# The first three v chunks in two column parts, and all later loads in one queue in order of use

**Trace summary.** How to read it: one execution, slowest core, us unless ns; L and a number is a source line. 1 busy time by engine, 2 the same in 40 slices (tenths; PEclk the granted TensorE clock), 3 DMA queues, 4 the chain that set the end, 5 groups by cost and what they waited for, 6 DMA issues and landing times.

```text
span 262.8 us, 4330 instructions; the slowest of 8 cores (261.5 to 262.8 us)
## 1 busy us (share of the span) xinstructions
PE 250.9 (95%) x1348; PEld 116.4 (44%) x1348; DVE 165.0 (63%) x273; ACT 96.9 (37%) x181; POOL 84.4 (32%) x107
## 2 busy tenths in 40 slices
PE   6969999999999999999999999999999999999990
PEld 2324555555545444444444444444444444444440
DVE  1652766667895844888857537888657327655475
ACT  2563333244246645342213462442134332222141
POOL 1379875002001398200001686000012980000011
PEclk9999999999999999999999999999999999999998
DMA  5999999999900795222203960222213300000025
GB/s 139 249 192 169 169 175 200 210 206 204 210 34 20 224 355 168 42 40 41 40 2 147 300 194 0 40 42 41 42 58 140 128 2 0 0 2 1 1 111 208
DMA packets 18184, 29.88 MB, mean 114 GB/s; under 512 B 10865, under 2 KB 12145, under 8 KB 17394
## 3 DMA queue, kind: packets, MB, share of 16 engines
q1 hardware_dynamic: 16290, 21.09, 27.0%
q0 software_dynamic: 1872, 8.52, 19.6%
HBM read 26.78 MB, written 9.24 MB: 137 GB/s over the span
## 4 chain that ended last, share of the span: by engine, by line
PE 82%; DMA 11%; DVE 2%; issue 1%; POOL 1%; SPq 1%; ACT 0%; DVEq 0%; POOLq 0%; ACTq 0%
PE pP L409 59%; PE pO L450 11%; PE pP L450 11%; DMA w_in_bf<-w_in 7%; DMA xt<-xp 4%; PE pW L419 1%; PE pT L382 1%; DVE xsb L688 0%; SPq L972 0%; POOL w_in_bf L871 0%; DVE xt L782 0%; DVE xt L774 0%; DVE sa L761 0%; DVEq L118 0%; ACT junk L548 0%
## 5 line engine op out<-in xcount | busy, mean ns | idle before, releaser
L409 PE MATMUL pP<-hT,w_in_bf 128*128 128x512 bf16 x768 | 171.8, 379 | 0.9 <-DVE hT L704 0.7
L409 PEld LDWEIGHTS pP<-hT,w_in_bf 128*128 128x128 bf16 x768 | 73.8, 98 | 87.3 <-issue 1.5
L536 ACT ACTIVATE junk<-xt 128x1025 bf16<-128x1025 f32 (+1 forms) x33 | 34.9, 1058 | 48.0 <-DVE xt L774 40.5
L881 POOL TENSOR_TENSOR rh<-ssh,neghalf 128x1 f32<-128x1 f32 (+1 forms) x17 | 9.3, 547 | 103.4 <-ACT junk L536 102.2
L614 ACT ACTIVATE A<-cu_ext,consts_sb 128x512 f32<-128x512 f32 x16 | 11.5, 722 | 49.2 <-DVE cu_ext L743 46.8
L881 POOL TENSOR_TENSOR rx<-ssx,neghalf 128x1 f32<-128x1 f32 (+1 forms) x17 | 9.9, 587 | 61.4 <-ACT junk L536 61.4
L450 PE MATMUL pP<-w_out_bf,mix 128*128 128x512 bf16 x128 | 29.3, 379 | 0.0
L450 PE MATMUL pO<-w_out_bf,mix 128*128 128x512 bf16 x128 | 29.1, 379 | 0.0
L790 DVE SCALAR_TENSOR_TENSOR xt<-xt,rh,fgb 128x1024 f32<-128x1024 f32 (+1 forms) x16 | 22.7, 1419 | 3.9 <-POOL rh L881 3.9
L911 POOL TENSOR_TENSOR s2buf<-v_ext 128x526 f32<-128x526 f32 (+3 forms) x16 | 22.9, 1432 | 2.0
L754 DVE SCALAR_TENSOR_TENSOR A<-cu_ext,consts_sb,A 128x512 f32<-128x512 f32 x16 | 12.0, 752 | 14.9 <-ACT A L614 14.9
(11 more groups left out here) (88 smaller groups left out, 189.2 us busy)
## 6 DMA issues: line engine op xcount, KB each, us to landing
xt<-xp SPq DMA_DIRECT2D x16, 512.0 KB, 6.0
yp<-xt SPq DMA_DIRECT2D x15, 512.0 KB, 2.9
w_in_bf<-w_in POOLq DMA_DIRECT2D x4, 1024.0 KB, 27.0
w_out_bf<-w_out POOLq DMA_DIRECT2D x2, 1024.0 KB, 34.7
w_in_bf<-w_in POOLq DMA_DIRECT2D x4, 256.0 KB, 8.1
w_in_bf<-w_in POOLq DMA_DIRECT2D x2, 512.0 KB, 11.2
fgb<-fg SPq DMA_DIRECT2D x1, 512.0 KB, 30.5
yp<-xt SPq DMA_DIRECT2D x2, 256.0 KB, 2.1
```

Source lines behind the costliest of these rows:

```text
L409: ins = t.matmul(bank[:, 0:n], lhsT=w_in[:, off + kc * width:off + kc * width + 128], rhs=hT_of(b)[:, kc, 0:n], start=(kc == 0), stop=(kc ...
L536: t.activation(out=junk[0:m, 0:D + 1], in_=with_eps(gs), func=AF.Square, scale=1.0 / ROOT_D, accum_out=dst[0:m, gs:gs + 1]).then_inc(a_sq. ...
L881: t.tensor_tensor(out=dst[0:m, gs:gs + 1], in0=src[0:m, gs:gs + 1], in1=neghalf[0:m, :], op=ALU.pow).then_inc(done.up(gs), 1)
```

**Old kernel.**

| what | value |
|---|---|
| time, median of 3 runs | 265.91 us (265.54 to 266.2) |
| profiled execution, span of its slowest core | 262.8 us (cores 261.5 to 262.8) |
| TensorE (PE) busy | 250.9 us, 95% |
| VectorE (DVE) busy | 165.0 us, 63% |
| ScalarE (ACT) busy | 96.9 us, 37% |
| GpSimd (POOL) busy | 84.4 us, 32% |
| chain that ended last | PE 82%, DMA 11%, DVE 2%, issue 1%, POOL 1% |
| DMA, first 12 of 40 slices of the span, tenths busy | 5 9 9 9 9 9 9 9 9 9 9 0 |

**Reference program.**

```python
h = rmsnorm(x) * norm_g                       # x: (tokens, 1024)
b, c, u, z_a, v, z_b = split(h @ w_in, ...)   # w_in: 1024 x 3072, six parts of 512 columns
y_a = b * conv3(c * u) * silu(z_a)            # causal, 3 taps per channel
# v in 4 groups of 128 channels, with trailing windows of 2, 4, 8 and 16 tokens
pooled = window_mean(v) - v
y_b = (pooled @ pool_w per group) * pool_scale * silu(z_b)
y = rmsnorm(x + concat(y_a, y_b) @ w_out) * final_g
```

**Modification.** Block 0's v chunks of groups 3, 2 and 1 are computed in two parts: columns 0 to 383 (tiles x0 to x2) and columns 384 to 511 (tile x3); the first such part stands ahead of tile 3's transposes. ScalarE copies both halves of tile 2, and VectorE normalises tile 3 without a copy of tile 2 ahead of it. The sample's v chunks and its transposes move behind block 0's v chunks. GpSimd asks for the first two weight pieces as soon as x0 has landed, ahead of `rstd` of x0. The piece of u, c, za and b for j = 0 (1024 KB) becomes two pieces. The loads of the sample state, x4 to x7 and `fgb` move from SyncE's queue to GpSimd's, and `w_out` moves up, so that all of them are issued behind the weight pieces (the state ahead of the last one) and ahead of the window sums. The sample's x is asked for when x3 has landed.

```diff
 W_PIECES = [[(COL_V + 128 * g, 128)] for g in GS_DOWN] + [[(COL_ZB + 256, 256)], [(COL_ZB, 256)]] + [
+    [(COL_U, 128), (COL_C, 128)], [(COL_ZA, 128), (COL_B, 128)]] + [
     [(COL_U + 128 * j, 128), (COL_C + 128 * j, 128), (COL_ZA + 128 * j, 128), (COL_B + 128 * j, 128)]
-    for j in range(4)]
+    for j in range(1, 4)]
...
         for b in range(4):
-            CHUNKS += [(x, "v", g) for x in GROUP[b] for g in GS_DOWN]
-            CHUNKS += [(x, "zb", g) for g in GS_DOWN for x in GROUP[b]]
+            CHUNKS += [(b, "v", g) for g in GS_DOWN]
+            for g in GS_DOWN:
+                CHUNKS += [(b, "zb", g)] + ([(S, "v", g), (S, "zb", g)] if b == 0 else [])
             for j in range(4):
...
                 pe.wait_ge(d_xs.sem, d_xs.n(gs))
-                if gs == 16:
-                    pe.wait_ge(d_ev.sem, d_ev.n(2))
                 pe.wait_ge(a_ev.sem, a_ev.n(gs) - 1)
...
                 ins.then_inc(pe_tr.up(gs), 1)
+
+            def evacuated(gs):
+
+                pe.wait_ge(a_ev.sem, a_ev.n(gs))
+                if gs in (0, 1, 3):
+                    pe.wait_ge(d_ev.sem, d_ev.n(gs))
+
+            def project_first(i, lo, hi):
+
+                c = (0, "v", i)
+                bank = pP[PLACE[c]]
+                if PLACE[c] < 2:
+                    pe.wait_ge(d_g.sem, d_g.n(PLACE[c]))
+                for gs in range(lo // 128, hi // 128):
+                    evacuated(gs)
+                piece, off, width = W_TABLE[COLS["v"] + 128 * i]
+                pe.wait_ge(m_w[piece], 16)
+                for kc in range(NKC):
+                    ins = t.matmul(bank[:, lo:hi], lhsT=w_in[:, off + kc * width:off + kc * width + 128],
+                                   rhs=hT[0][:, kc, lo:hi], start=(kc == 0), stop=(kc == NKC - 1))
+                if hi == 512:
+                    ins.then_inc(pe_ch.up(c), 1)
...
             keep_busy(4)
+            project_first(3, 0, 384)
             first_transposes(3)
-            for g in GS_DOWN:
-                project(0, "v", g)
-                if g == 1:
-                    transposes(16, 0)
-            for g in GS_DOWN:
-                project(S, "v", g)
+            project_first(2, 0, 384)
+            project_first(1, 0, 384)
+            for g in (3, 2, 1):
+                project_first(g, 384, 512)
+            project_first(0, 0, 512)
+            transposes(16, 0)
             for g in GS_DOWN:
                 project(0, "zb", g)
+                project(S, "v", g)
                 project(S, "zb", g)
...
+            def first_evacuate_2():
+
+                for h in range(2):
+                    act.wait_ge(pe_tr.sem, pe_tr.n((2, h)))
+                    t.activation(out=hT[0][:, 4 * h:4 * h + 4, 256:384], in_=first_bank(2, h),
+                                 func=AF.Copy).then_inc(a_ev.up((2, 0) if h == 0 else 2), 1)
+
             def evacuate(gs):
...
             first_evacuate(1)
-            first_evacuate(2)
+            first_evacuate_2()
             first_evacuate(3)
...
                 take_v(0, g)
-                if g == 1:
-                    evacuate(16)
-            for g in GS_DOWN:
-                take_v(S, g)
+            evacuate(16)
             for g in GS_DOWN:
                 take_zb(0, g)
+                take_v(S, g)
                 take_zb(S, g)
...
             first_normalise(0)
-            for gs in range(3):
-                first_normalise(gs + 1)
-                first_evacuate(gs)
+            first_normalise(1)
+            first_evacuate(0)
+            first_normalise(2)
+            first_evacuate(1)
+            first_normalise(3)
             first_evacuate(3)
...
+            def load_x(gs):
+                t.dma_start(out=xt[gs][:, :], in_=xp[gs * 128:(gs + 1) * 128, :]).then_inc(m_xq[gs - 4], 16)
+
             def rstd(kind, gs):
...
             pool.wait_ge(p_id.sem, p_id.n("half"))
+            pool.wait_ge(m_x[0], 16)
+            w_piece(0)
+            w_piece(1)
             rstd("x", 0)
-            w_piece(0)
-            rstd("x", 1)
-            w_piece(1)
-            rstd("x", 2)
             w_piece(2)
             w_piece(3)
+            rstd("x", 1)
+            w_piece(4)
+            rstd("x", 2)
+            w_piece(5)
             rstd("x", 3)
-            w_piece(4)
-            w_piece(5)
             w_piece(6)
+            w_piece(7)
             t.dma_start(out=pw[:].rearrange("p g d -> p (g d)"), in_=pw_d).then_inc(m_pw, 16)
+            w_piece(8)
             rstd("x", 16)
-            w_piece(7)
-            w_piece(8)
             w_piece(9)
+            t.dma_start(out=v_ext_s[:, :, 0:240], in_=sp_d).then_inc(m_sp, 16)
+            w_piece(10)
+            load_x(4)
+            load_x(5)
+            w_out_half(0)
+            w_out_half(1)
+            load_x(6)
+            load_x(7)
+            t.dma_start(out=fgb[:], in_=fg_d).then_inc(m_fg, 16)
             for g in GS_DOWN:
                 window_sums(0, g)
-            w_out_half(0)
-            w_out_half(1)
             for g in GS_DOWN:
...
             t.dma_start(out=gain_row, in_=ng_d).then_inc(m_g, 16)
-            for gs in (0, 1, 2, 3, 16):
+            for gs in range(4):
                 load_x(gs)
+            sp.wait_ge(m_x[3], 16)
+            load_x(16)
             t.dma_start(out=consts[:], in_=const_d).then_inc(m_const, 16)
-            t.dma_start(out=v_ext_s[:, :, 0:240], in_=sp_d).then_inc(m_sp, 16)
-            sp.wait_ge(m_w[6], 16)
-            load_x(4)
-            load_x(5)
-            sp.wait_ge(m_w[7], 16)
-            load_x(6)
-            load_x(7)
-            t.dma_start(out=fgb[:], in_=fg_d).then_inc(m_fg, 16)
             store_y(0)
...
             load_x(8)
```

More of the change, by code:

```diff
@@ L262, in build_program @@
         a_sq = Count(sem("a_sq"), SQ)
-        a_ev = Count(sem("a_ev"), SUBS[:9])
+        a_ev = Count(sem("a_ev"), [0, 1, (2, 0)] + SUBS[2:9])
         a_ch = Count(sem("a_ch"), [c for c in CHUNKS if c[1] in ("v", "zb", "u", "za")])
@@ L270, in build_program @@
         d_xs = Count(sem("d_xs"), HALVES + list(range(8, 16)))
-        d_ev = Count(sem("d_ev"), range(4))
+        d_ev = Count(sem("d_ev"), [0, 1, 3])
         d_ch = Count(sem("d_ch"), [c for c in CHUNKS if c[1] in ("c", "b")])
@@ L289, in build_program @@
         m_x = [sem(f"m_x{i}") for i in range(NXS)]
+        m_xq = [sem(f"m_xq{i}") for i in range(4, 8)]
         m_xs = sem("m_xs")
@@ L311, in x_landed @@
         def x_landed(gs):
-            return (m_xs, 16) if gs == 16 else (m_x[gs % NXS], 16 * (gs // NXS + 1))
+            if gs == 16:
+                return m_xs, 16
+            if gs in range(4, 8):
+                return m_xq[gs - 4], 16
+            return m_x[gs % NXS], 32 if gs in range(8, 12) else 16
         def out_bank(gs, h):
@@ L393, in project @@
                     pe.wait_ge(evac(was).sem, evac(was).n(was))
-                elif place < 2:
-                    pe.wait_ge(d_g.sem, d_g.n(place))
                 if kind == "v" and i < 2 and b in (1, 2, 3):
@@ L404, in project @@
                             continue
-                        pe.wait_ge(a_ev.sem, a_ev.n(gs))
-                        if gs < 4:
-                            pe.wait_ge(d_ev.sem, d_ev.n(gs))
+                        evacuated(gs)
                 for kc in range(NKC):
@@ L444, in out_matmul @@
                     else:
+                        pe.wait_ge(a_ev.sem, a_ev.n(3))
                         pe.wait_ge(d_ev.sem, d_ev.n(3))
```

**Effect.** The kernel now needs 2.0% more time.

The changed kernel took 271.52 us (median), the kernel before 265.95: ratio 1.0201, 95% interval 1.0161 to 1.0242, so 5.6 us slower.

What follows compares the result with a forecast made beforehand. The prediction took TensorE to bound the kernel from its first v chunk at 18.61 us. GpSimd's delay of 3.9 to 5.9 us, less 2.9 of slack, left 1 to 3: 265.9 + 1.7 = 267.6 us, range 264.8 to 269.6.

Steps and rivals of the forecast that it cites:

- ten issues in place of three: GpSimd between tile 16's rstd and the first window sum: seven more issues of 0.55 us, 3.9 us more.
- the sample's tile 16: Sample's x, asked for only when x3 is there: its rstd estimated 1 to 2 us later.
- 2.9 us of slack: VectorE before chunk b of j=0: pool_out and times_c could end at 38.4, against b's old start at 41.49.
- the early start: TensorE, first v part ahead of tile 3's transposes: 0.7 to 1.2 us estimated gain, but chunk b waits in any case.
- only shifted: TensorE behind block 0: hardly idles, so shifted work shifts the end and isn't caught up; no clock loss counted.
- Its sum: Whole kernel: GpSimd's delay of 3.9 to 5.9 us leaves 1 to 3 us of loss; 1.7 us taken.

**Why the prediction had the path right and the time too short.**

The main cause: chunk b of j=0 (part b of the projection for the first 128 channels, which needs a bank that VectorE empties only after the pooling differences) starts late because GpSimd starts block 0's window sums 7.57 us later (28.96 in place of 21.39). That leaves TensorE idle for 5.63 us and drops its clock. Core by core the sums start 6.8 to 8.6 us later. With the sums put ahead of seven of the issues, and nothing else changed, the idle shrank to 2.06 us and the time fell from 271.5 to 267.6 us.

- The prediction said that ten issues in place of three cost GpSimd 7 x 0.55 = 3.9 us. Measured: 3.80. Right.
- It said that the sample's tile 16, asked for only when x3 has landed, gets its `rstd` 1 to 2 us later. Measured: 3.77, and 3.0 to 5.0 core by core. This term was too small. Its load, asked for at 12.7 us, took 8.8 us to land among the weight pieces, and ScalarE idled 3.0 us for it. With it asked for at once, the `rstd` came at 19.84 in place of 22.91, and the time was 269.8 us.
- It gave VectorE 2.9 us of slack ahead of chunk b. Measured: 7.57 us of delay became 4.63, so 2.94 were covered (2.6 to 3.2 core by core). Right. The first 2.9 us of delay cost nothing, the rest costs in full, so two delays on one path cost more together than the sum of what each would cost alone.
- It said that the early start would not help, as chunk b waits in any case. Right: TensorE was done with the chunk ahead of it on average 1.0 us before chunk b's old start (from 1.8 before it to 0.4 behind it, core by core), and then waited 5.5 to 5.6 us.
- It took TensorE's work behind the delay as only shifted, and put the clock at nothing. This is the step that failed outright: behind the gap the granted clock was 0.50, and the same chunks took 2.42 us more. With matmuls of no use in the gap the clock stayed at 1.00 and the time fell by 2.0 us to 269.5, just inside the range, which ended at 269.6. The Trainium skill, "TensorE: Matmul & The Clock Gate", section "What's actually happening", says that the array's clock is halved unless activity releases it; the 0.50 in this trace agrees.
- Its sum was 3.9 + (1 to 2) - 2.9, which is 2.0 to 3.0; the prediction wrote 1 to 3 and took 1.7 us, below what its own terms give. With the measured terms it is 3.80 + 3.77 - 2.94 = 4.63, and 2.42 for the clock: 7.05 us. The time grew by 5.6 us and the range ended at 3.7. The 7.05 sets the slowest core of the changed kernel against another core of the kernel before, in an execution that was quicker than any of its timed runs; on its timed runs (longest span mostly near 264.5) the slowest core's span grew by about 5.5 us.
- It didn't see x6. In the one queue x6 stands behind both halves of w_out, and ScalarE, where it waited for x6, could start its square only at 73.5 to 75.6 us; ScalarE's program has that square ahead of the copy of tile 4. In the changed kernel the late chunk b hid this wait. With both delays of GpSimd taken away (the seven issues behind the sums, the sample's x asked for at once) it became a wait of 3.56 us on TensorE, again with the clock at 0.50 behind it, and the time was 268.9 us. With x6 and x7 ahead of the second half of w_out as well it was 263.9 us, 0.7% faster than before the change (0.3 to 1.0%).

So the column parts and the early weights are not what made the kernel slower: with both kept, and only the place of the issues, the sample's x and x6 mended, it gains. What each of them gains by itself wasn't run.

**What to carry to other kernels.**

A load that moves to another engine's queue takes that engine's time at the place where it is issued (0.55 us each on GpSimd here); ask what stands behind it in that engine's program and how much slack its reader has, and add up all delays on that path before taking off the slack once. A queue "in order of use" must follow the order in which the engines' programs reach each load, and that includes a square that stands ahead of a copy which TensorE needs. When a wait is taken away, look for the next one that it hid, and price a gap of some us on TensorE with the slower matmuls behind it (here 1.3 to 2.4 us behind an idle of 5.5 to 5.6).

**What the runs showed of the hardware that was not expected.**

- Issue time was half of the delay, beside the late load of the sample's x. The Trainium skill, "DMA: Bandwidth & Descriptors", section "Issuing engines are not separate DMA queues", says that issuing on several engines saves only the time to start a DMA, which is usually small relative to the DMA itself. An issue is small here too (0.55 us against 38.5 us to landing for the x tiles in GpSimd's queue, and 5.7 us for those that SyncE's queue loads), but seven in a row ahead of the window sums took 3.67 us of GpSimd, and TensorE waited for what stood behind them.
- A small load was slow beside the weights: the sample's x (256 KB), issued by SyncE at 12.7 us while they were in flight, took 8.8 us to land. It had taken 11.9 us in the kernel before, where it was asked for at 3.5 us and so came in time. In the changed kernel the DMA was busy all that time (nine tenths or more in every slice from 7 to 67 us).
- The clock's level differed between cores of the same run. Behind the same idle of 5.6 us, chunk b took 3.57 us on core 3 and 3.29 us on core 1, whose next chunks were back at 0.40 and 1.89 us. Mean clocks of 0.990 and 0.991 on two cores and 0.98 on six go with that difference.
- The length of the idle alone did not settle whether the clock fell. Behind 1.7 to 2.1 us (the window sums ahead of seven issues) chunk b took 1.89 us on five cores and 2.89 and 3.54 us on two. Behind 3.0 to 3.6 us ahead of tile 5's transposes (both delays of GpSimd taken away) the clock from 76 to 80 us was 1.00 on two cores and 0.50 to 0.68 on five. Behind 5.5 to 5.6 us chunk b was slow on all eight.
